# A two-block transformer kernel: the first mixer's q, k, gate and v rows from high and low parts, the residual loaded again

### What does this kernel compute?

```python
h = rmsnorm(x, norm1_g[l])
proj = h @ w_in[l]                      # (512, 1024) @ (1024, 3128)
qa, ka, va, iq, ik, iw, qb, kb, vb, g_lr, r_gate = jnp.split(proj, split_points, axis=-1)
qa = rmsnorm(qa.reshape(bsz, s_len, A_HEADS, A_HEAD_DIM), q_norm_g[l])
ka = rmsnorm(ka.reshape(bsz, s_len, A_HEADS, A_HEAD_DIM), k_norm_g[l])
o_a = dsa_attention(qa, ka, va, iq, ik, iw, rel_bias)     # top-128 keys by an indexer
o_b = gla_chunked(qb, kb, vb, log_a)                      # linear attention in chunks of 64 rows
o_b = rmsnorm(o_b, gla_out_norm_g[l]) * jax.nn.silu(r_gate)
x = x + jnp.concatenate([o_a, o_b], axis=-1) @ w_out[l]   # the residual x is needed here again
x = x + hier_moe(rmsnorm(x, norm2_g[l]), ...)
# a second block follows, with its own mixer and experts
```

### What was edited?

For the 16 units of q, k, gate and v, the columns h_cols and each job's weights are split into a high part (a copy rounded to the matmul format fp32r, by ScalarE) and a low part (the difference, by VectorE). Each unit then makes three fp32r matmuls per chunk in place of one float32 matmul. High parts of the weights go into one ring of eight 128x512 buffers that all four jobs share, so that a job's high parts are made after the last unit of the job before. The high part of the columns overwrites x, which is loaded again at the start of the attention stage.

```diff
+    ring = [K.big_parts[:, 16384 + 512 * k:16896 + 512 * k] for k in range(4)] + [
+        K.small_parts[:, 1024:1536], K.small_parts[:, 1536:2048], K.gain_parts[:, 0:512], K.heads_parts[:, 8192:8704]]
+    rings = [ring, ring, ring, ring[0:7] + [K.hr_parts[:, 0:512]]]
...
+            def split_rows(name, g, t, dest, bank, func):
+                out = claim(bank)[:, :]
+                for c in range(KC):
+                    if t == 0:
+                        pe.wait_ge(w_low, KC * g + c + 1)
+                        if g == 0:
+                            pe.wait_ge(h_high_ready, c + 1)
+                    a_high = h_high[:, c, P * t:P * t + P]
+                    pe.matmul(out, a_high, rings[g][c], start=c == 0, stop=False)
+                    pe.matmul(out, a_high, low_part[g][:, c, :], start=False, stop=False)
+                for c in range(KC):
+                    if g == 0 and t == 0:
+                        pe.wait_ge(h_low_ready, c + 1)
+                    mm = pe.matmul(out, h_low[:, c, P * t:P * t + P], rings[g][c], start=False, stop=c == KC - 1)
+                finish(mm, name, dest[:, t, :], out, func, 1.0, 0.0, None)
...
-                rows(f"{name}{first}", w, first, dest, loop_bank(), func)
+                split_rows(f"{name}{first}", job, first, dest, loop_bank(), func)
...
+            def high(g):                                            # ScalarE
+                act.wait_ge(K.w_in_slot[(3 + g) % 2], K.fill_of[3 + g])
+                if g >= 1:
+                    act.wait_ge(K.products, unit_at[marks[("q", "k", "rg")[g - 1] + "3"]])
+                if g == 3:
+                    act.wait_ge(K.products, mod_at[-1])
+                for c in range(KC):
+                    act.activation(rings[g][c], raw[g][:, c, :], ACT.Copy).then_inc(w_high, 1)
...
+            for c in range(KC):
+                act.activation(h_high[:, c, :], K.ht[:, c, :], ACT.Copy).then_inc(h_high_ready, 1)
+            copy_until("vb3")
+            act.wait_ge(ops_ready, 1)
+            high(0)
             copy_until("kdr1")
...
                 copy_until(f"{name}{2 * (c % 2) + 1}")
+                if c % 2 == 1 and c < NCH - 1:
+                    high(c // 2 + 1)
...
+            def low(g):                                             # VectorE
+                for c in range(KC):
+                    dve.wait_ge(w_high, KC * g + c + 1)
+                    dve.tensor_tensor(low_part[g][:, c, :], raw[g][:, c, :], rings[g][c].bitcast(F32), ALU.subtract).then_inc(w_low, 1)
...
             pick(8)
+            low(0)
+            dve.wait_ge(K.products, unit_at[marks["vb3"]])
+            for c in range(KC):
+                dve.wait_ge(h_high_ready, c + 1)
+                dve.tensor_tensor(h_low[:, c, :], K.ht[:, c, :], h_high[:, c, :].bitcast(F32), ALU.subtract).then_inc(h_low_ready, 1)
             mask(0)
...
                 pick(3)
+                if c % 2 == 1 and c + 1 < NCH:
+                    low(c // 2 + 1)
...
-              loads=[(K.router_w[:, :, 0:4], row_blocks(K.I, "w_router_group", 0, 4), K.router_in),
+              loads=[(K.x[:, t, :], K.I["x"][0, P * t:P * t + P, :], K.x_again) for t in range(T)] +
+                    [(K.router_w[:, :, 0:4], row_blocks(K.I, "w_router_group", 0, 4), K.router_in),
...
+            if x_ready:                                             # VectorE, output projection
+                dve.wait_ge(*x_ready)
             for t in range(T):
                 add(t)
```

More of the change, by code:

```diff
@@ L106, in build_program @@
         K.x = x_res[:, :].rearrange("p (t d) -> p t d", t=T)
-        K.hr = sb("h_rows", T * D)[:, :].rearrange("p (t d) -> p t d", t=T)
+        h_rows, K.hr_parts = sb_and_parts("h_rows", T * D)
+        K.hr = h_rows[:, :].rearrange("p (t d) -> p t d", t=T)
         ht, K.ht_parts = sb_and_parts("h_cols", T * D)
@@ L115, in build_program @@
         K.keep = sb("keep_mask", T * S)[:, :].rearrange("p (t s) -> p t s", t=T)
-        K.small = sb("small", 2048)
+        K.small, K.small_parts = sb_and_parts("small", 2048)
         junk, K.junk_parts = sb_and_parts("junk", 2 * D)
@@ L120, in build_program @@
         K.mod_row = sb("mod_row", 512, parts=1)
-        K.gain = sb("gain", D)
+        K.gain, K.gain_parts = sb_and_parts("gain", D)
         K.shift = sb("shift", D)
@@ L438, in taken_by @@
         return taken, marks[name] + 1
+    by_chunks = lambda a: a.rearrange("p (c s) -> p c s", c=KC)
+    h_high, h_low = by_chunks(K.x_parts[:, :]), by_chunks(K.ht_parts[:, :])
+    h_high_ready, h_low_ready = s("mix_h_high"), s("mix_h_low")
+    w_high, w_low = s("mix_weights_high"), s("mix_weights_low")
+    ring = [K.big_parts[:, 16384 + 512 * k:16896 + 512 * k] for k in range(4)] + [
+        K.small_parts[:, 1024:1536], K.small_parts[:, 1536:2048], K.gain_parts[:, 0:512], K.heads_parts[:, 8192:8704]]
+    rings = [ring, ring, ring, ring[0:7] + [K.hr_parts[:, 0:512]]]
+    raw, low_part = ([chunked(a[:, 4096 * (n % 2):4096 * (n % 2) + 4096], KC, 512) for n in range(3, 7)]
+                     for a in (K.big, K.big_parts))
     with nc.Block(no_gpsimd_drain=True) as block:
@@ L574, in _ @@
                 if first == 0:
-                    w = chunked(take_job(K, pe), KC, 512)
-                rows(f"{name}{first}", w, first, dest, loop_bank(), func)
+                    take_job(K, pe)
+                split_rows(f"{name}{first}", job, first, dest, loop_bank(), func)
                 if c + 1 < NCH:
@@ L579, in _ @@
                     scores(c + 1)
-                rows(f"{name}{first + 1}", w, first + 1, dest, loop_bank(), func)
+                split_rows(f"{name}{first + 1}", job, first + 1, dest, loop_bank(), func)
                 if first + 2 == T:
@@ L1036, in first_attention @@
     K.router_in, K.router_loads = K.sem("router1_weights_arrived"), 2
+    K.x_again = K.sem("x_arrived_again")
     K.router_w = chunked(K.small[:, 1408:1408 + 36 * KC], KC, 36)
@@ L1176, in output_and_ranks @@
 def output_and_ranks(K, tag, preload, m, width, router, gate=None, gate_ready=None, vectors=(), gain=None,
-                     gain_ready=None, scale=None, shift=None, keep_rows=False, shared=None):
+                     gain_ready=None, scale=None, shift=None, keep_rows=False, shared=None, x_ready=None):
     nc, E = K.nc, m.E
@@ L1389, in first_output @@
     output_and_ranks(K, "out1", K.moe1, m, 36, hier_router(K, m), gain=K.gain[:, :], gain_ready=(K.gain2_in, 16),
-                     vectors=[(K.gain[:, :], bcast(K.I["norm2_g"][0], P), K.gain2_in)], keep_rows=True)
+                     vectors=[(K.gain[:, :], bcast(K.I["norm2_g"][0], P), K.gain2_in)], keep_rows=True,
+                     x_ready=(K.x_again, 16 * T))
 class ExpertWeights:
```

### What did one profiled run look like?

How to read it: one execution, slowest core, us unless ns; L and a number is a source line. 1 busy time by engine, 2 the same in 40 slices (tenths; PEclk the granted TensorE clock), 3 DMA queues, 4 the chain that set the end, 5 groups by cost and what they waited for, 6 DMA issues and landing times. The chain is left out here.

```text
span 1967.3 us, 24773 instructions
## 1 busy us (share of the span) xinstructions
PE 1793.4 (91%) x7962; PEld 1157.1 (59%) x7962; DVE 1007.1 (51%) x1976; ACT 781.6 (40%) x1404; POOL 559.0 (28%) x435
## 2 busy tenths in 40 slices
PE   6989999989989959999999699899999999999992
PEld 3434447754333327776788575577766766666661
DVE  1766416431111136632633344677777776767673
ACT  2411226311110135633632122566655555555551
POOL 4997707011111118901100000222322222222321
PEclk9889999989999979999999799999999999999996
DMA  5353410658999953322022444599999999999973
GB/s 192 129 181 107 171 43 4 253 190 358 407 404 397 359 179 110 106 86 91 1 86 90 163 177 160 186 343 340 348 325 327 333 328 337 329 326 325 320 262 108
DMA packets 116829, 441.71 MB, mean 225 GB/s; under 512 B 27428, under 2 KB 31924, under 8 KB 79368
## 3 DMA queue, kind: packets, MB, share of 16 engines
q1 hardware_dynamic: 93672, 406.94, 54.8%
q0 software_dynamic: 23040, 33.64, 7.4%
q10 hardware_dynamic: 32, 0.04, 0.0%
HBM read 438.34 MB, written 55.11 MB: 251 GB/s over the span
## 5 line engine op out<-in xcount | busy, mean ns | idle before, releaser
L1882 DVE TENSOR_TENSOR big_parts<-big,h_cols_parts 128x1024 fp32r<-128x1024 f32 x256 | 305.7, 1222 | 47.2 <-ACT h_cols_parts L1935 41.2
L2146 POOL DMA_INDIRECT acc_scratch<-heads,small x80 | 131.5, 1644 | 529.4 <-DVE small L1913 296.8
L1935 ACT ACTIVATE h_cols_parts<-big 128x1024 fp32r<-128x1024 f32 x256 | 262.8, 1059 | 27.9 <-PE bank L1841 23.2
L1872 PE MATMUL bank<-big,heads 128*128 128x512 f32 x512 | 235.2, 602 | 0.8 <-ACT heads L1943 0.8
L1839 PE MATMUL bank<-h_cols_parts,heads_parts 128*128 128x512 f32 x512 | 206.2, 403 | 2.2 <-DVE heads_parts L1902 2.2
L1841 PE MATMUL bank<-h_cols_parts,heads_parts 128*128 128x512 f32 x512 | 200.8, 392 | 0.0
L1840 PE MATMUL bank<-big_parts,heads_parts 128*128 128x512 f32 x512 | 200.0, 391 | 0.0
L1872 PEld LDWEIGHTS bank<-big,heads 128*128 128x128 f32 x512 | 92.1, 190 | 92.8 <-issue 91.8
L458 PE MATMUL bank<-big,h_cols 128*128 128x512 f32 x320 | 144.1, 605 | 0.3 <-ACT heads L608 0.3
L1968 ACT ACTIVATE heads<-bank 128x512 f32<-128x512 f32 x64 | 38.3, 598 | 239.5 <-DMA acc_scratch<-heads,small 213.5
L1517 PE MATMUL bank<-big,heads 128*64 128x512 f32 x512 | 118.5, 617 | 14.7 <-DMA big<-in_w_exp_up_dram 13.9
(11 more groups left out here) (438 smaller groups left out, 3335.2 us busy)
## 6 DMA issues: line engine op xcount, KB each, us to landing
big<-in_w_exp_gate_dram SPq DMA_DIRECT2D x96, 1024.0 KB, 13.4
big<-in_w_exp_up_dram SPq DMA_DIRECT2D x96, 1024.0 KB, 20.5
big<-in_w_exp_down_dram SPq DMA_DIRECT2D x72, 1024.0 KB, 22.8
big<-in_w_in_dram SPq DMA_DIRECT2D x13, 2048.0 KB, 8.7
x_res<-in_w_exp_down_dram SPq DMA_DIRECT2D x16, 1024.0 KB, 25.0
junk<-in_w_mod_dram SPq DMA_DIRECT2D x12, 1024.0 KB, 5.1
spare<-in_w_mod_dram SPq DMA_DIRECT2D x12, 1024.0 KB, 6.4
big<-in_w_out_dram SPq DMA_DIRECT2D x4, 2048.0 KB, 9.1
```

Source lines behind the costliest of these rows:

```text
L1872: mm = pe.matmul(b_y[half][:, :], hidt[:, b, P * j:P * j + P], dn[q][:, j, 512 * half:512 * half + 512], start=j == 0, stop=j == FH - 1)
L1882: dve.tensor_tensor(gu_low[q][:, :, part, :], gu[q][:, :, part, :], gu_high[:, :, part, :].bitcast(F32), ALU.subtract).then_inc(w_low, 1)
L1935: act.activation(gu_high[:, :, part, :], gu[q][:, :, part, :], ACT.Copy).then_inc(w_high, 1)
L2146: return pool.indirect_dma_start(out=K.acc_dram, out_offset=bass.IndirectOffsetOnAxis(at, 0), in_=rows, in_offset=None, bounds_check=S - 1 ...
```

### How fast was the old version?

| | before |
|---|---|
| median of 3 runs | 1969.74 us |
| profiled execution: its time, its span | 1969.31 us, 1967.3 us |
| TensorE matmul busy | 1793.4 us (91%) |
| TensorE weight load, VectorE, ScalarE, GpSimd busy | 59%, 51%, 40%, 28% |
| mean granted TensorE clock | 0.96 |
| `big<-in_w_in_dram`, issue to landing (page, section 6) | 8.7 us median, 2048 KB each |

### What was expected?

TensorE was taken to set the pace in the loop. From 1969.7 us, 21.8 came off for the units, 19.1 returned at the job changes and 9.3 was added for the clock: 1976 us, range 1964 to 1983.

### Did it help?

About level: a run takes 0.48% more time than it did.

| | before | after |
|---|---|---|
| median of 19 runs each | 1968.91 us (1964.38 to 1975.32) | 1979.94 us (1971.28 to 1990.15) |
| profiled execution: its time, its span | 1969.31, 1967.3 us | 1981.91, 1980.2 us |
| attention starts at (first matmul) | 296.3 us | 305.9 us |

The kernel became slower: the ratio is 1.0048, 95% interval 1.0034 to 1.0061, which is 6.7 to 12.0 us of 1968.91. The prediction was 1976 us, in a range of 1964 to 1983.

A forecast was written before the change was run, and what follows sets the result against it.

The forecast's parts named there:

- The gain of the units: In the loop: a float32 unit takes 7.1 us, its 24 fp32r replacements about 5.6; sixteen units save about 22 us.
- The first change (q): At the q job: ScalarE's high copies stand ahead of the transposed keys' copies, about 4.6 us idle, plus clock loss.
- The second change (k): At the k job: sums and outputs hide nearly all of the making of the parts, leaving 0.7 us.
- The third change (gate): At the gate job: late weights, then eight copies, only then the pair blocks, about 9.4 us, plus clock loss.
- The fourth change (v): At the v job: same order without late weights, 4.4 us, plus perhaps 1.5 us for the clock.
- The clock: After idle gaps TensorE's matmuls slow: 7.8 us at the first and third change, perhaps 1.5 at the fourth.
- The reload of x: After the loop: x lands again long before it is added, so the rest of the kernel should keep its time.
- The way by which the kernel would have come out at 1963 us: At the job changes: gaps too broken up to lower the clock, the third shorter by half; not slower, about 1963 us.

### Why the time rose by half a per cent, and why the prediction held

Main cause: the high and low parts of each job's weights are made at the change of jobs, where TensorE waits for them or for copies that stand behind their making. Together with the lowered TensorE clock after those waits the four changes cost 30.4 us, while the sixteen cheaper units give back 22.3 us. Attention starts 9.6 us later, and the kernel takes 6.7 to 12.0 us longer (interval of the ratio). With the worst waits shortened by three moves of work (q's high parts made earlier, the gate weights issued earlier, the pair blocks copied ahead of the high parts), and the same arithmetic kept, the kernel took 1960.97 us against 1967.21 for the kernel before. With the parts of k, gate and v not made at all, and the same number of matmuls, attention started 5.0 us earlier than in the kernel before. Gains of single moves are read at the start of attention, from one profiled execution each.

**The gain of the units: right.** The step said 22 us for sixteen units, from 24 matmuls 0.23 us apart in place of 8 float32 ones. (Its two rounded figures, 7.1 and 5.6 us, would give 1.5 us a unit and 24 in all; the sum used 21.8.) Within a job two neighbouring units are copied 6.48 us apart, 7.88 before (small matmuls between them included): 1.4 us each, 22.3 in all. With the parts of three jobs not remade, the last change ran 1.4 us faster than in the kernel before, which is one unit's gain.

**The first change (q): the wait that was named came, but another one ended last.** The step said 4.6 us of idle time behind ScalarE's copies and 3.9 for the clock, 8.5 in all; it cost 12.2. The idle gap was 5.0 us. But the first unit could not end before VectorE had made all low parts, and that chain was left out: eight subtractions for the weights and eight for the columns stand one behind the other, from 149.93 to 165.28 us, and the unit's last matmul started at 165.34. This is VectorE's timeline of the kernel after:

```profile
149.93 3.64 DVE L729 TENSOR_TENSOR big_parts<-big,big_parts 128x512 fp32r<-128x512 f32 x4 [16.13 <-ACT big_parts L653]
...
157.39 7.89 DVE L836 TENSOR_TENSOR h_cols_parts<-h_cols,x_res_parts 128x512 fp32r<-128x512 f32 x8
```

The first unit was so copied 17.5 us behind the last one ahead of it, where 7.9 would be without a price: 9.6 us, in which the gap of 5.0 is contained. The other 2.7 are the second unit, copied 9.1 us after the first and not 6.5, at the lowered clock (0.50 for 6.2 us). Each subtraction had been priced at 0.69 us, from a stretch in which GpSimd is mostly idle; here the eight of the columns took 7.89 us, 0.99 each. With q's high parts made 14 us earlier, 11.6 of the 12.2 us were gone. That move shortens both waits at once; no run moved only the copies of the transposed keys.

**The second change (k): right.** Said 0.7 us, measured 0.2.

**The third change (gate): the waits and their order right, the sum near by luck.** The step said that the weights, tied to GpSimd's sum, land too late, that eight copies follow, and that the pair blocks come only then: 9.4 us and 3.9 for the clock, 13.3. Measured: 12.3, from a gap of 11.5 us (2.1 more than said) and a clock loss of 1.6 (2.3 less); the two errors cancel. The step held the issue of the weights at 208.6 us, but it hangs on the sum of the second loop step and moved with it (sum at 189.85 and issue at 217.63, 181.23 and 208.60 before: 27.8 and 27.4 us apart). The last k unit was copied 29.8 us behind that sum, 35.2 before, so the weights were issued only 2.0 us ahead of that copy, 7.9 before, and ScalarE had them 10.4 us after the issue, not 9. TensorE was said to get there about 5 us sooner than before; the last k unit was copied 3.2 us later, since the first change had cost more than the units before it gave back. The price of the first change is not what makes this gap long: with q's high parts made earlier it was 11.69 us. Issuing the weights earlier alone started attention 6.3 us sooner, copying the pair blocks first alone 7.1 us sooner.

**The fourth change (v): right in the sum.** Said 4.4 us and 1.5 for the clock, 5.9; measured 5.7 in all, from a gap of 3.6 us and 2.9 us of clock, less 0.5 us of small waits that the kernel before had there.

**The clock: it fell, but not where and as much as said.** Said were 3.9 us each behind the first and the third gap and 1.5 behind the fourth change's, 9.3 in all. By the granted clock it was 1.6, 1.6 and 2.9 us, and another 3.1 us behind the short waits of the first unit's second pass, which no step had. The 1.6 behind the first gap cost little, as the slow matmuls only ran into the wait for VectorE. Filling the gaps with matmuls that do nothing brought attention 4.8 us forward, of which 1.0 was there before the first gap; it did not keep the clock up behind the first unit's waits.

**The reload of x: right.** Said to cost nothing; attention started 9.6 us late and the output projection 9.7.

The sum came out 3 us low at the start of attention (6.6 against 9.6; 11 between the medians). The mis-sized term is the first change, 8.5 against 12.2 us. The other changes and the units' gain were together 2.2 us better than said, and 1.6 us arose ahead of the first and behind the last of the sixteen units. The way by which the kernel would have come out at 1963 us, gaps too broken up to lower the clock and the third one half as long, did not occur: small gaps of 0.34, 0.52 and 1.18 us were followed by the lower clock, and the third gap was longer than forecast.

### What carries over to other kernels?

- A cheaper matmul form needs operands that somebody makes. Price the making not by its share of an idle engine but at the place in each engine's order where it is put: what stands behind it, and who waits for that. Here, at the last change, eight copies of 4.2 us in all on ScalarE held up 1 us of copies that TensorE needed, and TensorE stood for 3.6 us.
- When several jobs share one ring of prepared operands, a job change can stop the pipeline: the four here cost 12.2, 0.2, 12.3 and 5.7 us, and only the second was hidden behind other work. Prepare across the change where a buffer allows it, and copy what TensorE waits for first.
- A load whose issue hangs on another engine's progress moves with that engine. If the consumer gets faster, look at what releases the load.

### What did the runs show of the hardware?

**VectorE and GpSimd slow each other.** A 128x512 subtraction took 0.63 us while GpSimd was idle (four in 2.50 us) and 0.99 us beside it (eight in 7.89 us, from 157.39 us); GpSimd's 128x512 scalar multiply took 1.56 us elsewhere in the loop and 2.40 us then. VectorE with GpSimd idle (it starts at 192.01), then GpSimd beside the columns' subtractions, kernel after:

```profile
189.72 2.50 DVE L729 TENSOR_TENSOR big_parts<-big,big_parts 128x512 fp32r<-128x512 f32 x4 [0.65 <-ACT big_parts L653]
```

```profile
192.01 2.16 POOL L871 TENSOR_SCALAR h_rows<-junk,cond 128x512 f32<-128x512 f32 x1 [14.87 <-PE bank L506]
```

```profile
157.02 2.40 POOL L871 TENSOR_SCALAR junk<-junk,cond 128x512 f32<-128x512 f32 x1
159.50 1.33 POOL L874 TENSOR_TENSOR h_rows<-h_rows,junk 128x512 f32<-128x512 f32 x1
160.94 2.40 POOL L871 TENSOR_SCALAR junk<-junk,cond 128x512 f32<-128x512 f32 x1
...
168.16 1.56 POOL L871 TENSOR_SCALAR spare<-spare,cond 128x512 f32<-128x512 f32 x1
```

The Trainium skill states the rule behind it, in "SBUF — State Buffer", section "Who interferes with whom": a VectorE instruction with two inputs in SBUF contends with a GpSimd instruction that reads SBUF. The trace agrees: the subtraction has two such inputs, and it took 0.63 us without GpSimd and 0.99 beside its multiplies.

**float32 against fp32r.** A 128x128 by 128x512 float32 matmul occupied 0.86 us from start to start, an fp32r one 0.23, a ratio of 3.7, so three of the latter save 20% here. The Trainium skill, "FP8 and Floating Point Precision", section "TensorE Precision Notes", puts true float32 at four passes of high and low parts; the measured 3.7 is close to that.

**The clock falls after quite different gaps.** The granted clock was at its lower level behind idle times of 3.60 and 11.47 us, but also behind 2.02 us (0.53 over the next 3.4 us, in the kernel with the three moves) and behind three waits of 2.0 us in sum. Behind waits of 0.88 and 0.35 us it stayed full. Where it fell in the kernel after, it stayed low for some 3 to 6 us of work; behind the same gap of 3.60 us at the last change it cost 2.9 us there and about 1.7 us where the gate weights were issued earlier (0.72 over 6 us). In the run with filled gaps it stayed full from 153 to 159 us and fell to 0.63 from 165 to 171, where the waits were not filled.
